# Recurrence of a hybrid decoder block: where VectorE scales the next head's key pairs, and where TensorE makes the query's product

### What is the reference?

```python
def gated_delta_rule(q, k, v, g, beta):
    gc = jnp.cumsum(g, axis=-1)
    g_last = gc[..., -1]
    decay = jnp.exp(jnp.where(causal, gc[..., :, None] - gc[..., None, :], -jnp.inf))
    k_beta = k * beta[..., None]
    a_mat = jnp.where(strict, jnp.einsum('bhcid,bhcjd->bhcij', k_beta, k) * decay, 0.0)
    t_mat = a_mat + jnp.eye(l, dtype=q.dtype)
    u = triangular_solve(t_mat, v * beta[..., None])
    w = triangular_solve(t_mat, k_beta * jnp.exp(gc)[..., None])
    attn = jnp.einsum('bhcid,bhcjd->bhcij', q, k) * decay
    ...
    def step(s, inp):
        q_c, w_c, u_c, a_c, k_c, gl_c = inp
        v_new = u_c - jnp.einsum('bhld,bhde->bhle', w_c, s)
        o = jnp.einsum('bhld,bhde->bhle', q_c, s) + jnp.einsum('bhlm,bhme->bhle', a_c, v_new)
        s = s * gl_c[..., None, None] + jnp.einsum('bhld,bhle->bhde', k_c, v_new)
        return s, o

# around it: RMS norm of x, one input projection (1024 -> 9,000 odd columns) for 6 gated-delta heads,
# 6 mLSTM heads and 4 memory-attention heads, a gate for each group, one output projection
# (2048 -> 1024), the residual add and a last RMS norm; everything in float32
```

### What was edited?

VectorE's preparation of the next head is placed otherwise: `key_squares` behind step 3 instead of 4, `scales` behind step 4 instead of 5, and the eight scaled pairs as three behind step 5, three behind step 6 and two behind step 7, instead of four and four. `g_pair` still rises after the fourth and the eighth pair. On TensorE the query's product of the last step, with the wait in front of it, is issued behind the last solve instead of ahead of the filler that precedes the solve. Nothing is computed otherwise and no instruction is added.

```diff
-            def pairs(h, half):
-
-                dve.wait_ge(S["g_kk"], 2 * h + half + 1)
-                for c in range(4 * half, 4 * half + 4):
-                    ins = dve.scalar_tensor_tensor(out=ex[:, c, :], in0=ps[:, 4 + half, (c % 4) * P:(c % 4 + 1) * P],
+            def pairs(h, first, last):
+
+                for c in range(first, last):
+                    dve.wait_ge(S["g_kk"], 2 * h + c // 4 + 1)
+                    ins = dve.scalar_tensor_tensor(out=ex[:, c, :], in0=ps[:, 4 + c // 4, (c % 4) * P:(c % 4 + 1) * P],
                                                    scalar=sm[:, weight_row(h), c:c + 1], in1=ex[:, c, :],
                                                    op0=ALU.mult, op1=ALU.mult)
-                ins.then_inc(S["g_pair"], 1)
+                    if c % 4 == 3:
+                        ins.then_inc(S["g_pair"], 1)
...
-            for half in range(2):
-                pairs(0, half)
+            pairs(0, 0, NC)
...
+                if c == 3:
+                    key_squares(h + 1)
                 if c == 4:
-                    key_squares(h + 1)
-                if c == 5:
                     scales(h + 1)
-                if c == 6:
-                    pairs(h + 1, 0)
-                if c == 7:
-                    pairs(h + 1, 1)
+                if c >= 5:
+                    pairs(h + 1, 3 * (c - 5), min(3 * (c - 4), NC))
...
-                    if c == OWN:
-                        if h + 1 < GH:
-                            pe.wait_ge(S["g_pair"], 2 * h + 3)
-                        else:
-                            pe.wait_ge(S["m_hs"], MH)
-                        pe.matmul(ps[:, 4, 0:P], qt[:, h % 2, :], state[:, :], start=True, stop=True).then_inc(S["g_qs"], 1)
                     fill(h, f"y{c}", cum)
                     if c == 0:
                         pe.wait_ge(S["g_mt"], ABOVE * (h + 1))
                     else:
                         pe.wait_ge(S["g_r"], 7 * h + c)
                     pe.matmul(ps[:, 3, 0:P], minv_t[:, c, :], vc[:, 0, :] if c == 0 else rhs[:, c % 2, :],
                               start=True, stop=True).then_inc(S["g_y"], 1)
+                    if c == OWN:
+                        if h + 1 < GH:
+                            pe.wait_ge(S["g_pair"], 2 * h + 3)
+                        else:
+                            pe.wait_ge(S["m_hs"], MH)
+                        pe.matmul(ps[:, 4, 0:P], qt[:, h % 2, :], state[:, :], start=True, stop=True).then_inc(S["g_qs"], 1)
```

### Where does the old version spend its time?

One profiled execution on the slowest core, in us unless ns is written; L12 is line 12 of the kernel. 1 busy time (PEld: TensorE's weight loads), 2 busy tenths in 40 slices (PEclk: granted clock), 3 DMA queues, 4 the chain that ended last, 5 costly groups with the idle time before them and its releaser, 6 DMA issues.

```text
span 602.7 us, 12343 instructions; the slowest of 8 cores (592.9 to 602.7 us)
## 1 busy us (share of the span) xinstructions
PE 562.1 (93%) x5075; PEld 508.8 (84%) x5075; DVE 390.0 (65%) x968; ACT 311.2 (52%) x645; POOL 44.7 (7%) x75
## 2 busy tenths in 40 slices
PE   7699989999999999999989999999999999998974
PEld 3467789888998889998889978899888998998863
DVE  4776498718346796358844677555689537766774
ACT  5657564337364356534545816467265663445621
POOL 6311100000001001010010100010000101000000
PEclk9988999999999999999979999999999999999988
DMA  7942054822503424002220042400434302314610
GB/s 183 246 140 71 0 158 142 222 56 60 153 1 105 114 62 139 22 1 80 72 79 1 14 134 83 127 15 2 141 80 131 89 2 71 111 48 142 222 59 35
DMA packets 75578, 54.43 MB, mean 90 GB/s; under 512 B 16561, under 2 KB 73728, under 8 KB 75522
## 3 DMA queue, kind: packets, MB, share of 16 engines
q1 hardware_dynamic: 75522, 53.64, 31.8%
HBM read 52.32 MB, written 1.31 MB: 89 GB/s over the span
## 4 chain that ended last, share of the span: by engine, by line
PE 69%; DVE 17%; DMA 5%; ACT 5%; issue 4%; SPq 0%; POOL 0%; DVEq 0%; POOLq 0%; ACTq 0%
PE ps L1594 27%; PE ps L1588 19%; DVE w_lo L1056 6%; PE ps L2033 2%; ACT w_hi L744 2%; PE ps L1745 2%; DMA w_raw<-in_w_in 2%; DVE block_step L1356 2%; DVE b_inv L1359 1%; PE ps L1609 1%; PE ps L2040 1%; DVE kc L1129 1%; PE ps L1893 1%; DMA x_in<-in_x 1%; PE ps L2013 1%
## 5 line engine op out<-in xcount | busy, mean ns | idle before, releaser
L1594 PE MATMUL ps<-w_hi,xn_hi 128*128 128x256 f32 x512 | 152.6, 298 | 0.3 <-DVE w_lo L1056 0.3
L1594 PE MATMUL ps<-w_lo,xn_hi 128*128 128x256 f32 x512 | 148.6, 290 | 0.0
L1594 PE MATMUL ps<-w_hi,xn_lo 128*128 128x256 f32 x512 | 148.5, 290 | 0.0
L1056 DVE TENSOR_TENSOR w_lo<-w_raw,w_hi 128x512 fp32r<-128x512 f32 x172 | 111.5, 684 | 11.8 <-ACT w_hi L744 11.3
L1594 PEld LDWEIGHTS ps<-w_hi,xn_hi 128*128 128x128 f32 x512 | 98.2, 192 | 1.4 <-DVE w_lo L1056 1.0
L1594 PEld LDWEIGHTS ps<-w_hi,xn_lo 128*128 128x128 f32 x512 | 98.0, 191 | 0.6
L1594 PEld LDWEIGHTS ps<-w_lo,xn_hi 128*128 128x128 f32 x512 | 98.2, 192 | 0.2
L1588 PE MATMUL ps<-xn_hi,w_hi 128*128 128x512 f32 (+1 forms) x240 | 90.8, 379 | 1.9 <-DVE w_lo L1056 1.9
L1588 PE MATMUL ps<-xn_hi,w_lo 128*128 128x512 f32 (+1 forms) x240 | 90.1, 375 | 0.0
L1588 PE MATMUL ps<-xn_lo,w_hi 128*128 128x512 f32 (+1 forms) x240 | 89.8, 374 | 0.0
L744 ACT ACTIVATE w_hi<-w_raw 128x2048 fp32r<-128x2048 f32 (+1 forms) x44 | 82.3, 1875 | 7.2 <-DMA w_raw<-in_w_in 3.7
(11 more groups left out here) (328 smaller groups left out, 1075.6 us busy)
## 6 DMA issues: line engine op xcount, KB each, us to landing
w_raw<-in_w_in SPq DMA_DIRECT2D x19, 1024.0 KB, 5.6
w_raw<-in_w_in SPq DMA_DIRECT2D x24, 512.0 KB, 5.4
x_in<-in_x SPq DMA_DIRECT2D x8, 512.0 KB, 8.5
w_raw<-in_w_mem_kv SPq DMA_DIRECT2D x4, 1024.0 KB, 7.6
w_raw<-in_w_out SPq DMA_DIRECT2D x8, 512.0 KB, 4.8
w_raw<-in_w_out SPq DMA_DIRECT2D x4, 640.0 KB, 4.6
x_in<-in_mem SPq DMA_DIRECT2D x2, 512.0 KB, 5.8
w_raw<-in_w_out SPq DMA_DIRECT2D x4, 256.0 KB, 4.6
```

Of the source, the lines that this page charges most:

```text
L1056: ins = dve.tensor_tensor(low, w_raw[at], w_hi[at].bitcast(F32), ALU.subtract)
L1594: return pe.matmul(dst, (xh, xh, xl)[term][:, k, :], (wh, wl, wh)[term][:, k, :], start=(j == 0), stop=(j == UNIT - 1))
```

### What were the times without the change?

| what | value |
|---|---|
| time, median of 3 runs | 603.43 us (601.54 to 603.83) |
| the profiled execution's own time | 604.38 us |
| its span (core 1, the slowest) | 602.7 us |
| spans of the eight cores | 592.9 to 602.7 us |
| TensorE matmul busy | 562.1 us (93%) |
| VectorE busy | 390.0 us (65%) |
| ScalarE busy | 311.2 us (52%) |
| GpSimd busy | 44.7 us (7%) |
| chain that ended last | PE 69%, DVE 17%, DMA 5%, ACT 5%, issue 4% |

### Faster or slower?

Change in run time: -0.43%.

The changed kernel takes 599.57 us (median of 19 runs), beside 602.18 us for the kernel before (19 runs) measured in the same sessions. The ratio is 0.9957 with a 95% interval of 0.9943 to 0.9972, so about 2.6 us are gained (1.7 to 3.4 us).

The account below looks back on a forecast made before the run. The prediction took TensorE to bound the kernel inside the recurrence, with late VectorE work paid in full. 4.0 less 1.1 less 0.9 made 2.0 us gained, for 601.4 us, between 599.3 and 603.4 us.

Parts of the forecast that it names:

- TensorE bounds the kernel inside the recurrence: In the recurrence TensorE issues in order with projections filling gaps, so what VectorE delivers late is paid in full.
- The wait for the pairs: Query's product, five heads: wait for the fourth scaled pair goes, 0.1 to 0.2 us left; gain 0.8 us a head, 4.0 us.
- The squares in step 3: VectorE takes the squares in step 3, 0.28 us; four of five heads have no slack there, 1.1 us lost.
- Step 4: In step 4 of the recurrence, about 1 us of slack takes the scales free.
- Three pairs in the place of the scales in step 5: In step 5, scales of 0.67 us change for three pairs of 0.84 us: 0.17 us a head, 0.9 us lost.
- The cut of the next head: After step 7 keeps two pairs, it starts over a microsecond sooner; TensorE hardly waits for the inversion, so counted as nothing.
- The way to a slower kernel: Late ScalarE sums at step 3's squares or shifted low parts: about 0.8 us more per link, 605.5 us; slower chance 0.07.
- All three terms: In five recurrences: 4.0 us gained from the pairs' wait, 1.1 us lost in step 3, 0.9 us lost in step 5.

### Why was the prediction right, and which of its terms were mis-sized?

The main cause of the gain is that TensorE no longer stands still in the last step of each recurrence. Before the change the query's product waited for the next head's fourth scaled pair and held back the projections behind it. From the solve of step 6 (steps are counted from 0 to 7) to the recurrence's last product, the one behind the last solve, the five heads took 3.40 us less in all (4.95 us less up to the last solve, 1.55 us more from there to the last product). Right sides that come later in earlier steps took back 1.30 us of it. The five recurrences went from 159.66 to 157.55 us, 2.11 us less. The measured time fell by 2.6 us (1.7 to 3.4 us).

- The prediction said that TensorE bounds the kernel inside the recurrence, so that what VectorE delivers late is paid in full. The direction held in every step: the distances between solves moved where a wait for VectorE moved, on all eight cores alike to 0.05 us a recurrence. The price is not the wait of the rows, though. In the second head the wait was 0.30 us and 0.56 us were gained; in the first it was 0.91 us and 0.83 us were gained.
- The wait for the pairs was to go, for 0.8 us a head and 4.0 us in all. The mechanism was right and the size too large: the gain is 3.40 us. The forecast's own figures did not give 4.0 us. The waits were 3.9 us in all, and with the 0.1 to 0.2 us a head that it left behind, 2.9 to 3.4 us remain. It took 0.9 us for every head, but the second head waited only 0.30 us, as the timeline of PE in the kernel before shows:

```profile
270.22 0.49 PE L2027 MATMUL ps<-state,qt 128*128 128x128 f32 x2 [0.30 <-DVE ex L1240]
```

  Four heads gave 0.56 to 0.95 us and the fifth only 0.23 us. In the fifth, VectorE makes a low part of the weights between the pairs and the right side, and so the last solve waits 0.67 us in the place of the query's product (timeline of DVE in the changed kernel, fifth head, last step):

```profile
505.87 0.86 DVE L1240 SCALAR_TENSOR_TENSOR ex<-ps,sm,ex 128x128 f32<-128x128 f32 x3
506.65 0.68 DVE L1056 TENSOR_TENSOR w_lo<-w_raw,w_hi 128x512 fp32r<-128x512 f32 x1
507.25 0.34 DVE L1529 SCALAR_TENSOR_TENSOR rhs<-ps,tab,vc 128x128 f32<-128x128 f32 x1
```

- The squares in step 3 were to cost 0.28 us in four of the five heads, 1.1 us. They cost 0.27 to 0.28 us in three heads, 0.83 us. In the second head the distance did not change, so that step has slack there. In the fifth VectorE waits there for ScalarE's high part of the weights in any case, and the squares fill a part of that wait. It was 1.37 us before and is 1.10 us after. The timeline of DVE, fifth head, step 3, first in the kernel before and then in the changed one, shows it:

```profile
494.45 0.69 DVE L1056 TENSOR_TENSOR w_lo<-w_raw,w_hi 128x512 fp32r<-128x512 f32 x1 [1.37 <-ACT w_hi L744]
```

```profile
490.95 0.28 DVE L1224 TENSOR_TENSOR pair_q<-ex,upper 128x128 f32<-128x128 f32 x1
492.34 0.69 DVE L1056 TENSOR_TENSOR w_lo<-w_raw,w_hi 128x512 fp32r<-128x512 f32 x1 [1.10 <-ACT w_hi L744]
```

- Step 4 was to take the scales free. It held: the distance from the solve of step 4 to that of step 5 did not move by more than 0.01 us in any head.
- Three pairs in the place of the scales in step 5 were to cost 0.17 us a head, 0.9 us. They cost 0.09 to 0.10 us, 0.48 us in all. Three pairs hold up what follows by 0.78 us (192.10 to 192.88), not the 0.84 us that three quarters of 1.12 us gave, and the scales took 0.67 us.
- The cut of the next head was to start over a microsecond sooner, and this was counted as nothing. The nothing is borne out as far as it can be seen: the first stretch between recurrences is 44.17 us in both kernels (median over the cores), and the five together are 231.3 and 231.5 us. But the premise was wrong: the cut hardly starts sooner. In four heads it starts 1.15 to 1.50 us behind the recurrence's last product in both kernels, to 0.01 us, and only in the fifth 0.74 us sooner (1.27 against 2.01 us). VectorE's sum for the head's output (`og`) stands ahead of the cut and waits for ScalarE, so that the time which the two pairs left free became a longer wait: 0.99 us in the first head, where it was 0.25 us. The timelines of DVE, first head, in the kernel before (last product at 197.44 us) and in the changed one (last product at 199.00 us):

```profile
198.38 0.29 DVE L1556 TENSOR_TENSOR og<-og,ps 128x128 f32<-128x128 f32 x1 [0.25 <-ACT og L1015]
198.59 1.22 DVE L1251 TENSOR_TENSOR raw<-ex,block_mask 128x1024 f32<-128x1024 f32 x1
```

```profile
199.95 0.29 DVE L1554 TENSOR_TENSOR og<-og,ps 128x128 f32<-128x128 f32 x1 [0.99 <-ACT og L1015]
200.15 1.22 DVE L1252 TENSOR_TENSOR raw<-ex,block_mask 128x1024 f32<-128x1024 f32 x1
```

- The way to a slower kernel, squares that find ScalarE's sums late or low parts shifted so that each link waits longer, did not come up. The squares followed VectorE's instruction before them at once in all five heads on all eight cores.

All three terms were too large, 4.0, 1.1 and 0.9 us against 3.40, 0.83 and 0.48 us. One is a gain and two are costs, so the errors of 0.60 and 0.7 us cancel, and the forecast sum of 2.0 us stands beside 2.11 us in the traces. That closeness is luck. The forecast of 601.4 us was counted from 603.43 us, the median of three runs; over 19 runs the kernel before has 602.18 us, and so the measured 599.57 us lies near the lower end of the stated range (599.3 us), though the gain came out nearly as forecast.

What the forecast did not ask is which half of the change works. Either half alone takes the wait away. With VectorE's new placing alone the five recurrences take 157.62 us, with the query's product moved alone 157.29 us, and with both 157.55 us. Their gains do not add up, as both remove the same wait. VectorE's placing brings the costs of steps 3 and 5, and the move of the query's product has a cost of its own once the pairs are done sooner: in the fifth head, where the last solve waits in any case, the recurrence takes 32.45 us with it and 32.23 us without.

Nor is the spread of the pairs worth its place. With squares and scales sooner and the query's product moved, but four pairs and four as before, the recurrences take 154.73 us and the kernel 595.42 us (ratio 0.9897 to the kernel before, 0.9861 to 0.9934; the whole change has 0.9943 to 0.9972). The solve of step 6 had a standing wait of 0.58 us for its right side. With step 5 emptied of the scales, 0.68 us a head come back. Three pairs put there cost 0.77 us, more than the scales did.

In the sixth head the query's product has no pair to wait for. Its move shifts the last product by 0.21 us (26.99 against 26.78 us), and the rest of the kernel is shorter by the same (14.8 against 15.0 us). The remaining 0.5 us between 2.1 us in the recurrences and the 2.6 us measured lies within the interval and was not traced to anything.

### What carries over to other kernels?

When two engines hand work to and fro in a chain, go by steps, and ask of each whether the engine that bounds it stands waiting there. Work moved into a step with slack is free (the scales, in step 4), and work moved into one with a standing wait is paid (the pairs, in step 5: 0.77 us of distance for 0.78 us of work). On an engine that issues in order, try moving an instruction that waits behind the filler before trying to make its operand sooner. That alone gave all of the gain here, 2.37 us of the recurrences, at a cost of 0.03 us in one head of five. Once its operand is there in time, such an instruction can be filler itself, and moving it can cost (0.22 us in the fifth head). Two edits that remove the same wait do not add up. Where the cores run the same program, distances between recurring instructions resolve hundredths of a microsecond where the whole time resolves one or two.

### What did the runs show of the hardware?

- The idle time that a row of TensorE shows is less than the time for which its issue was held up. The timelines of PE, first head, solve of step 6 and the filler product before it, first in the kernel before and then with squares and scales sooner and nothing in step 5:

```profile
190.62 0.28 PE L1594 MATMUL ps<-w_hi,xn_lo 128*128 128x256 f32 x1
191.48 0.49 PE L2033 MATMUL ps<-rhs,minv_t 128*128 128x128 f32 x2 [0.58 <-DVE rhs L1531]
```

```profile
189.32 0.28 PE L1592 MATMUL ps<-w_hi,xn_lo 128*128 128x256 f32 x1
189.51 0.49 PE L2025 MATMUL ps<-rhs,minv_t 128*128 128x128 f32 x2
```

  Filler products start 0.12 us apart, and the wait is counted only from the modelled end of the last one, 0.28 us behind its start. The solve starts 0.86 us behind that filler product in the one kernel and 0.19 us in the other, 0.67 us less, and the distance from the solve before it fell by 0.68 us (4.36 to 3.68 us), although the row names 0.58 us. In the changed kernel the last solve of the first head has no wait in its row, yet it starts 0.35 us behind the last filler product (197.15 to 197.50 us), so about 0.2 us of held-up issue is in no wait's row.

- Eight cores with the same program agree to 0.05 us over a recurrence of some 31 us, but not over the stretches between, where the granted clock can differ. In the changed kernel the stretch from the third to the fourth recurrence took 50.24 us on core 3 and 47.17 us on core 4. Their rows, of the changed kernel (window, us, busy time of PE, PEld, DVE, ACT and POOL, granted clock, DMA share, GB/s), first core 3, then core 4:

```profile
346.80:397.00 50.20, 47.88 (x494) 42.52 (x494) 31.23 (x80) 23.62 (x49) 2.62 (x3) 0.97 0.30 81
```

```profile
346.10:393.30 47.20, 46.47 (x495) 41.11 (x494) 31.23 (x80) 23.63 (x49) 2.62 (x3) 1.00 0.30 80
```

The work is the same on both. The granted clock was 0.97 on the one and 1.00 on the other, and PE was busy 1.41 us longer. The lower of the two levels (1.2 GHz, where the other is 2.4 GHz) was granted in one piece of core 3's stretch, from 374.26 to 377.68 us, as the granted clock of 0.50 in this row shows:

```profile
374.30:377.60 3.30, 3.30 (x18) 3.30 (x17) 2.06 (x4) 0.28 (x1) 0.00 (x0) 0.50 0.47 159
```

Most of the rest is one wait of PE on core 3 for a low part of the weights; the waits of PE for that stretch hold no other line, and on core 4 the same wait was 0.7 us:

```profile
PE ps L1586 <- DVE w_lo L1056: 2.3, 1, 2.3
```

That wait of core 3 ended at 372.87 us, and the granted clock fell 1.4 us later. TensorE had no wait in a row between the two, and on core 4 the shorter wait was followed by no fall:

```profile
372.87 0.39 PE L1586 MATMUL ps<-xn_hi,w_hi 128*128 128x256 f32 x1 [2.32 <-DVE w_lo L1056]
```

Whether the wait is what made the clock fall was not tested.

- The same wait was followed by a fall of the clock on some cores and not on others. In the sixth head the solve of step 4 waits 1.6 to 1.7 us on all eight cores of the five kernels traced. On 9 of these 40 the granted clock fell to the lower level 1.0 to 1.8 us after that wait and stayed there for 3.41 us, and the solve of step 5 came 4.0 to 4.6 us behind that of step 4; on 28 of them it came after 3.12 to 3.13 us, with the clock at the upper level. In the five recurrences ahead of it no core of any kernel shows the lower level, which goes with their agreement to 0.05 us. The changed kernel on core 5, first the solve that waited, then the window behind it, with a granted clock of 0.50:

```profile
572.03 0.49 PE L2025 MATMUL ps<-rhs,minv_t 128*128 128x128 f32 x2 [1.60 <-DVE rhs L1529]
```

```profile
573.80:577.10 3.30, 3.30 (x17) 3.30 (x17) 1.38 (x5) 2.17 (x2) 0.00 (x0) 0.50 0.00 0
```
